# The last gathered row of an encoder layer in two halves, with fill products ahead of it and a shorter last normalisation

## What was changed

Half of the columns of a value row means 256 of each quarter's 512, and the host now lays out each row of `peer_v` so that all first halves come before all second halves. The 31 value rows before the last still come as whole rows of 8 KB. The last one comes as two gathers of 128 x 4 KB, with row numbers 2*id and 2*id+1 (`half_row`, made by VectorE between two dot products). Every row is now weighed in eight products of 256 columns, four into the first 256 columns of bank 2 and four into those of bank 4; the last row's two halves have a wait and a mark of their own. After each of the value rows with k = 26 to 30 TensorE does two further products of 128 x 128 weights (`ident`) with 256 columns of `x_rep` into bank 6, which nothing reads. Statistics are taken of each half; the spread tile and the summed one have 48 columns and not 24. ScalarE takes the root straight from the variance, with epsilon as a bias. The gain is copied with a factor -0.5, by which the Newton step has three instructions and not four. (x - mean)*gain and the last multiply-add each come in two halves of 256 columns; SyncE stores the first half and ScalarE the second. The first norm keeps its operations under the name `first_norm`; of the diff that part and the new tiles and semaphores are left out.

```diff
@@ -440,6 +450,8 @@
     O_BANKS = (0, 1, 6, 7)
     X_BANKS = (0, 2, 4, 6)
     QUERY_BANK, QUERY_T_BANK, KEY_S_BANK = (3, 4), (5, 6), (7, 1)
+    V_BANKS, FILL_BANK = (2, 4), 6
+    FILLED_ROWS, FILLERS = 5, 2
     DIL_SCALE, DIFF_SCALE = DH ** -0.5, DIFF_DQ ** -0.5
 
     def token_rows(n):
@@ -460,8 +472,8 @@
 
                     sp.dma_start(keysT[:], keys_t).then_inc(keys_in, 16)
             sp.wait_ge(final_done, 1)
-            sp.dma_start(out, final[:]).then_inc(stored, 16)
-            sp.wait_ge(stored, 16)
+            sp.dma_start(out[:, 0:HALF_W], final[:, 0:HALF_W]).then_inc(stored, 16)
+            sp.wait_ge(stored, HALVES * 16)
 
 
         @block.gpsimd
@@ -489,6 +501,14 @@
                     pool.wait_ge(dotted, last + 1)
                 elif last >= PICKS:
                     pool.wait_ge(row_used, last - PICKS + 1)
+                if g == 2 * PICKS - 1:
+                    pool.wait_ge(half_ready, 1)
+                    v_halves = peer_v.rearrange("e (h c) -> (e h) c", h=HALVES)
+                    for i in range(HALVES):
+                        nc.gpsimd.indirect_dma_start(
+                            rows[g % ROW_SLOTS][:, i * HALF_D:(i + 1) * HALF_D], None, v_halves,
+                            bass.IndirectOffsetOnAxis(half_row[:, i:i + 1], 0)).then_inc(half_in[i], 16)
+                    continue
                 nc.gpsimd.indirect_dma_start(
                     rows[g % ROW_SLOTS][:], None, peer_u if g < PICKS else peer_v,
                     bass.IndirectOffsetOnAxis(pick_row[:, k:k + 1], 0)).then_inc(row_in[g % ROW_SLOTS], 16)
@@ -609,7 +629,10 @@
             nc.scalar.copy(mixT[:], bank[0][:].rearrange("p (i q) -> p i q", i=PER)).then_inc(o_copied, 1)
             for j in range(4):
                 act.wait_ge(gain_spread, j + 1)
-                nc.scalar.copy(gains[:, j, :], bank[2 + j][:]).then_inc(gain_out, 1)
+                if j == 2:
+                    nc.scalar.activation(gains[:, j, :], bank[2 + j][:], ACT.Copy, scale=-0.5).then_inc(gain_out, 1)
+                else:
+                    nc.scalar.copy(gains[:, j, :], bank[2 + j][:]).then_inc(gain_out, 1)
             act.wait_ge(h1_turned, 1)
             nc.scalar.copy(h1T[:], bank[2][:].rearrange("p (i q) -> p i q", i=PER)).then_inc(h1_copied, 1)
             for u in range(UNITS):
@@ -638,8 +661,11 @@
                 nc.scalar.activation(acts[:, k], pre[:, k], ACT.Gelu).then_inc(gelued, 1)
 
             nc.scalar.activation(root_in[:], gate_s[:, 0, 0:1], ACT.Sqrt)
-            act.wait_ge(wide_var, 2)
-            nc.scalar.activation(root[:, 0:1], rstd[:, 0, 0:1], ACT.Sqrt).then_inc(wide_root, 1)
+            act.wait_ge(eps_filled, 1)
+            act.wait_ge(last_mean, 1)
+            nc.scalar.activation(root[:, 0:1], meanvar[:, 0, 1:2], ACT.Sqrt, bias=eps[:]).then_inc(wide_root, 1)
+            act.wait_ge(final_done, HALVES)
+            act.dma_start(out[:, HALF_W:W], final[:, HALF_W:W]).then_inc(stored, 16)
 
 
         @block.vector
@@ -862,33 +888,54 @@
...
+                dve.wait_ge(wide_root, 1)
+                nc.vector.scalar_tensor_tensor(h1[:], h1[:], rstd[:, 0, 1:2], gains[:, 1, :],
+                                               ALU.mult, ALU.add).then_inc(h1_done, 1)
+
+            def last_norm(sums):
+
+                halves = [slice(i * HALF_W, (i + 1) * HALF_W) for i in range(HALVES)]
+                for i, b in enumerate(V_BANKS):
+                    dve.wait_ge(row_used, PICKS + i)
+                    n = step_of(nc.vector.bn_stats(last_stats[:, i, :], bank[b][:, 0:HALF_W]))
+                dve.wait_ge(chain.sem, n)
+                shape = [P, N, HALVES * 6]
+                nc.vector.tensor_tensor(last_spread[:], last_stats[:].rearrange("p h s -> p (h s)").unsqueeze(1)
+                                        .broadcast_to(shape),
+                                        cst[:, C_CHUNK:C_CHUNK + N].unsqueeze(2).broadcast_to(shape), ALU.mult
+                                        ).then_inc(wide_st, 1)
+                dve.wait_ge(wide_sum, 2)
+                nc.vector.bn_aggr(meanvar[:, 0, :], sums.rearrange("p (n s) -> p n s", n=HALVES * N)).then_inc(last_mean, 1)
+                dve.wait_ge(last_mean, 1)
+                step_of(nc.vector.tensor_scalar(rstd[:, 0, 0:1], meanvar[:, 0, 1:2], LN_EPS, None, ALU.add))
+                for c, b in zip(halves, V_BANKS):
+                    step_of(nc.vector.scalar_tensor_tensor(final[:, c], bank[b][:, 0:HALF_W], meanvar[:, 0, 0:1],
+                                                           gains[:, 2, c], ALU.subtract, ALU.mult))
+                dve.wait_ge(wide_root, 2)
+                done(nc.vector.reciprocal(root[:, 1:2], root[:, 0:1]))
+                done(nc.vector.scalar_tensor_tensor(root[:, 2:3], root[:, 1:2], rstd[:, 0, 0:1], root[:, 1:2],
+                                                    ALU.mult, ALU.mult))
+                done(nc.vector.scalar_tensor_tensor(root[:, 3:4], root[:, 2:3], 3.0, root[:, 1:2],
+                                                    ALU.subtract, ALU.mult))
+                for c in halves:
+                    nc.vector.scalar_tensor_tensor(final[:, c], final[:, c], root[:, 3:4], gains[:, 3, c],
+                                                   ALU.mult, ALU.add).then_inc(final_done, 1)
 
 
             wait_used(dve, O0 + KT - 1)
-            wide_norm(0, bank[1], h1, bank[0][:, 0:N * 6], h1_done)
+            first_norm(bank[1], bank[0][:, 0:N * 6])
 
 
             for u in range(UNITS):
@@ -963,11 +1010,17 @@
                                                pre[:, k:k + 1]).then_inc(dotted, 1)
                 if k == TOPK + 1:
                     coefficients(0)
+                if k == TOPK + 2:
+                    nc.vector.memset(eps[:], LN_EPS).then_inc(eps_filled, 1)
+                    for i in range(HALVES):
+                        n = step_of(nc.vector.tensor_scalar(half_id[:, i:i + 1], pick_id[:, UNITS - 1, TOPK - 1:TOPK],
+                                                            float(HALVES), float(i), ALU.mult, ALU.add))
+                    dve.wait_ge(chain.sem, n)
+                    nc.vector.tensor_copy(half_row[:], half_id[:]).then_inc(half_ready, 1)
             coefficients(1)
 
 
-            dve.wait_ge(row_used, PICKS)
-            wide_norm(1, bank[2], final, bank[3][:, 0:N * 6], final_done)
+            last_norm(bank[3][:, 0:N * HALVES * 6])
 
 
         @block.tensor
@@ -1330,14 +1383,31 @@
 
 
             pe.wait_ge(residual, 2)
-            nc.tensor.matmul(bank[2][:], ident, final[:], start=True, stop=False)
-            for k in range(PICKS):
+            for i, b in enumerate(V_BANKS):
+                nc.tensor.matmul(bank[b][:, 0:HALF_W], ident, final[:, i * HALF_W:(i + 1) * HALF_W], start=True, stop=False)
+
+            def weigh_half(k, i):
+
+                for n in range(N):
+                    c = i * HALF_D + n * HALF_W
+                    ins = nc.tensor.matmul(bank[V_BANKS[i]][n * OWN:(n + 1) * OWN, 0:HALF_W], spread_coef[:, k, :],
+                                           rows[(PICKS + k) % ROW_SLOTS][:, c:c + HALF_W], start=False, stop=k == PICKS - 1)
+                return ins
+
+            for k in range(PICKS - 1):
                 wait_row(pe, PICKS + k)
                 if k % TOPK == 0:
                     pe.wait_ge(coef_ready, k // TOPK + 1)
-                tiles_of_32(bank[2], spread_coef[:, k, :], rows[(PICKS + k) % ROW_SLOTS], False, k == PICKS - 1
-                            ).then_inc(row_used, 1)
-            sum_stats(1, bank[3][:, 0:N * 6])
+                for i in range(HALVES):
+                    ins = weigh_half(k, i)
+                ins.then_inc(row_used, 1)
+                if k >= PICKS - 1 - FILLED_ROWS:
+                    for _ in range(FILLERS):
+                        nc.tensor.matmul(bank[FILL_BANK][:, 0:HALF_W], ident, x_rep[:, 0:HALF_W], start=True, stop=True)
+            for i in range(HALVES):
+                pe.wait_ge(half_in[i], 16)
+                weigh_half(PICKS - 1, i).then_inc(row_used, 1)
+            sum_stats(1, bank[3][:, 0:N * HALVES * 6], last_spread)
 
 
 def kernel(x, ln_emb_g, ln_emb_b, w_in, dil_norm_g, lambda_q1, lambda_k1, lambda_q2, lambda_k2, subln_g, w_out,
@@ -1387,7 +1457,7 @@
         "ln_gains": a(np.stack([np.asarray(v)[0].reshape(N, W) for v in (ln1_g, ln1_b, ln2_g, ln2_b)], axis=1)),
         "keys_t": a(np.asarray(peer_sub_keys)[0].transpose(3, 0, 1, 2).reshape(P, 2 * PEER_HEADS, N_KEYS)),
         "peer_u": a(np.asarray(peer_u)[0]),
-        "peer_v": a(np.asarray(peer_v)[0]),
+        "peer_v": a(np.asarray(peer_v)[0].reshape(-1, N, HALVES, HALF_W).transpose(0, 2, 1, 3).reshape(-1, D)),
     }
     tokens = np.asarray(x)[0]
     in_maps = [{"x": a(tokens[core_order(c)]), "constants": shape_constants(c), **shared} for c in range(CORES)]
```

(26 more changed lines are left out.)

11 lines of the change are left out of this document (6 added, 5 removed).

## The program it belongs to

```python
def peer_ffn(h, w_query, sub_keys, expert_u, expert_v):
    ...
    top_s, pos = lax.top_k(cand, PEER_TOPK)
    idx = jnp.take_along_axis(cand_idx, pos, axis=-1)
    g = jax.nn.softmax(top_s, axis=-1)
    ...
    def block(args):
        xb, ib, gb = args
        u = expert_u[ib]
        a = gb.astype(xb.dtype) * jax.nn.gelu(jnp.einsum('tkd,td->tk', u, xb), approximate=False)
        return jnp.einsum('tk,tkd->td', a, expert_v[ib])
...
        ffn = peer_ffn(h, peer_w_query[l], peer_sub_keys[l], peer_u[l], peer_v[l])
        h = layer_norm(DEEPNORM_ALPHA * h + ffn, ln2_g[l], ln2_b[l])
```

## Where the time went without the edit

| | |
|---|---|
| Median of 3 runs | 478.39 us (477.94 to 478.57) |
| Profiled execution, device time | 478.08 us |
| Its slowest core (core 6), first to last instruction | 476.2 us |
| The other cores | 471.0 to 475.8 us |
| PE busy | 307.2 us (65%), 2618 products and 2618 weight loads |
| DVE busy | 158.5 us (33%) |
| ACT busy | 45.2 us (9%) |
| POOL busy | 93.6 us (20%) |
| DMA | 155.53 MB, mean 327 GB/s over the span |

### One profiled run, no edit

How to read it: one execution, slowest core, us unless ns; L and a number is a source line. 1 busy time by engine, 2 the same in 40 slices (tenths; PEclk the granted TensorE clock), 3 DMA queues, 4 the chain that set the end, 5 groups by cost and what they waited for, 6 DMA issues and landing times.

```text
span 476.2 us, 5982 instructions; the slowest of 8 cores (471.0 to 476.2 us)
## 1 busy us (share of the span) xinstructions
PE 307.2 (65%) x2618; PEld 130.4 (27%) x2618; DVE 158.5 (33%) x323; ACT 45.2 (9%) x110; POOL 93.6 (20%) x75
## 2 busy tenths in 40 slices
PE   5699999999999999989685331000000465656663
PEld 1244435655658555522232010000000000000000
DVE  2822055313132111120206019999996200000002
ACT  1201112111221100030010011000000100000000
POOL 0100000000000000000002722888886222200000
PEclk9999999999999999968788555555555555555556
DMA  7999999999999899999999999999999999999991
GB/s 222 268 345 345 341 348 332 349 317 343 331 341 348 303 319 337 340 347 343 346 343 338 321 332 348 341 345 338 343 334 323 349 331 338 343 347 344 337 353 54
DMA packets 21807, 155.53 MB, mean 327 GB/s; under 512 B 2434, under 2 KB 2690, under 8 KB 2962
## 3 DMA queue, kind: packets, MB, share of 16 engines
q1 hardware_dynamic: 12096, 87.30, 54.4%
q0 software_dynamic: 9216, 67.11, 41.2%
q10 hardware_dynamic: 468, 0.72, 0.8%
HBM read 154.86 MB, written 0.26 MB: 326 GB/s over the span
## 4 chain that ended last, share of the span: by engine, by line
PE 42%; DMA 15%; another core or an unknown queue 12%; POOL 9%; DVE 4%; issue 2%; ACT 2%; ACTq 0%; SPq 0%
PE bank L978 12%; DMA rows<-peer_v,pick_row 10%; POOL rows L492 9%; PE bank L1138 7%; PE bank L1204 6%; DMA ring<-w_query 5%; PE bank L1105 5%; PE bank L1230 3%; PE bank L1037 3%; PE bank L984 2%; PE bank L1249 1%; PE bank L1145 0%; ACT qw L544 0%; PE bank L1292 0%
## 5 line engine op out<-in xcount | busy, mean ns | idle before, releaser
L978 PE MATMUL bank<-rows,spread_coef 128*32 128x512 f32 x256 | 61.9, 1060 | 110.5 <-DMA rows<-peer_v,pick_row 110.5
L962 DVE CUSTOM_DVE_ANT_0 rows<-rows,x_rep 128x2048 f32<-128x2048 f32 x32 | 71.3, 2287 | 4.4 <-DMA rows<-peer_u,pick_row 4.3
L492 POOL DMA_INDIRECT rows<-peer_v,pick_row x32 | 46.5, 1454 | 39.2 <-PE bank L978 27.7
L492 POOL DMA_INDIRECT rows<-peer_u,pick_row x32 | 43.9, 1370 | 49.9 <-DVE pick_row L937 40.7
L978 PEld LDWEIGHTS bank<-rows,spread_coef 128*32 128x32 f32 x256 | 6.5, 141 | 165.8 <-DMA rows<-peer_v,pick_row 165.8
L867 DVE BATCH_NORM_STATS2 wide_stats<-bank 128x6 f32<-128x512 f32 x2 | 1.4, 699 | 120.8 <-PE bank L978 120.8
L478 POOL TENSOR_TENSOR rms<-rms,mhalf 128x4 f32<-128x4 f32 x1 | 1.0, 1013 | 187.0 <-DVE rms L859 187.0
L1306 PE MATMUL bank<-ring,h1T 128*32 128x256 f32 x256 | 22.1, 503 | 16.0 <-DMA ring<-w_query 12.8
L1027 PE MATMUL bank<-ring,hT 128*128 128x512 f32 x64 | 32.0, 647 | 0.0
L1204 PE MATMUL bank<-probsT,h 128*128 128x512 f32 (+2 forms) x76 | 31.6, 545 | 0.0
L1138 PE MATMUL bank<-hT,qwT_even 128*128 128x256 f32 x96 | 25.8, 393 | 0.0
(11 more groups left out here) (168 smaller groups left out, 255.6 us busy)
## 6 DMA issues: line engine op xcount, KB each, us to landing
ring<-w_q SPq DMA_DIRECT2D x16, 1024.0 KB, 27.9
ring<-w_v SPq DMA_DIRECT2D x16, 1024.0 KB, 24.8
ring<-w_out SPq DMA_DIRECT2D x16, 1024.0 KB, 9.4
ring<-w_query SPq DMA_DIRECT2D x16, 1024.0 KB, 19.6
ring<-w_k SPq DMA_DIRECT2D x12, 1024.0 KB, 32.7
ring<-w_k_rot SPq DMA_DIRECT2D x4, 1024.0 KB, 25.0
h<-x SPq DMA_DIRECT2D x2, 1024.0 KB, 9.4
keysT<-keys_t SPq DMA_DIRECT2D x1, 1024.0 KB, 12.9
```

Of the source, the lines that this page charges most:

```text
L492: nc.gpsimd.indirect_dma_start(rows[g % ROW_SLOTS][:], None, peer_u if g < PICKS else peer_v, bass.IndirectOffsetOnAxis(pick_row[:, k:k + ...
L962: nc.vector.tensor_tensor_reduce(u_rows[:], u_rows[:], x_rep[:], 1.0, 0.0, ALU.mult, ALU.add, pre[:, k:k + 1]).then_inc(dotted, 1)
L978: ins = nc.tensor.matmul(out_bank[n * OWN:(n + 1) * OWN, :], stationary, tile[:, n * W:(n + 1) * W], start=start, stop=stop)
```

## Timing with the edit

The kernel needs nearly the same time, 0.22% less.

The changed kernel takes 477.16 us (median of 20 runs), the kernel before 478.17 in the 20 runs beside them. The ratio is 0.9978 with a 95% interval of 0.9971 to 0.9985: 1.05 us less, where I had forecast 1.5. In some executions the cores of one die, or of both, run at a lower clock for the whole kernel; ratios leave these executions out, and means over cores leave out the cores of those dies.

A forecast was written before the change was run, and what follows sets the result against it. The prediction took DMA traffic of 155 MB plus the tail after the last byte as the bound. Its eight tail steps summed to -1.48 us, from 478.39 to 476.9 us; forecast 476.6 to 477.4, 8-in-10 range 475.9 to 478.2.

The forecast's parts named there:

- first rival: TensorE's clock stays at 1.2 GHz in the last rows and the fills become the bound: 480.8 us; chance 0.07.
- the third: Rival: clock rises and falls again between rows; 479.2 us, or 477.3 if it falls only after the fills; chance 0.07.
- (1): Products after the last gather: only the second half remains, at the high clock, 0.64 us and not 1.93; -1.29 us.
- (3): Spread, sum and aggregation of the statistics handle 24 more columns: +0.08 us.
- (4): Subtraction of the mean in two pieces costs one further piece: +0.13 us.
- (5): Newton step of the root has one instruction less: -0.21 us.
- (6): Last multiply-add in two pieces, for the second store: +0.13 us.
- (7): Output in two stores, the first issued about 0.4 us ahead: -0.25 us.
- fourth rival: Pieces give back their saving: stores in each other's way, two engine instructions dearer; 477.7 us, chance 0.11.
- (8): Landing of the last row's second half, with more gather pieces and two more instruction blocks: +0.20 us, bounds 0 and +1.3.
- Second rival: Halves land later than the whole row did: 477.9 us with +1.0, 478.9 with the whole 2.0 us; chance 0.12.

The follow-up runs named there:

- f1: Kernel before plus only two fill products behind each of value rows k = 26 to 30; ratio 1.0002 to the kernel before.
- e4: Changed kernel without the ten fill products; ratio 0.9969 to the kernel before.
- f2: Kernel before plus five small unused products behind each of value rows k = 1 to 25; ratio 1.0023 to the kernel before.
- e3: Changed kernel with the last value row in one whole gather; median 478.68 us, kernel before 478.75, only two executions that count.
- e2: Changed kernel plus five small unused products behind each of value rows k = 1 to 25; ratio 0.9984 to the kernel before.
- the version with 21 blocks: Changed kernel with the 31 earlier value rows in 512-column products and one statistics instruction; run twice, ratios 0.9967 and 1.0002 to the kernel before.
- e1: Changed kernel with the 31 earlier value rows in 512-column products and one statistics instruction, first run; ratio 0.9967 to the kernel before.

## Afterwards

### Why the forecast held, and where it did not

The forecast of 476.9 us (measured 477.16) had the sign, the mechanism and most of the size. The time is nearer than the gain (0.26 us off, and 0.43), by luck: the forecast started from 478.39, and the kernel before stood at 478.17 beside the changed one. By its steps:

- **Clock.** Right. It is up during k = 27 and was forecast from k = 28. The first rival (it stays at 1.2 GHz) is out, and so is the third on the profiled changed kernel, though f1's core 5 shows that a row 2.4 us late brings it about. The Trainium skill's rule on oscillation ("TensorE: Matmul & The Clock Gate"), that short bursts between waits for DMA start cold, agrees with the rows at 0.50 before and with this core; the waits of 0.90 and 1.35 us that the fills leave open didn't bring the clock down on the changed kernel.
- **(1) Last products.** -1.29 forecast, -1.14 measured over 8 cores, 0.64 us each half. But fills and halving overlap: the fills alone bring 0.8 of it (2.3 to 1.5 in f1, core 5 left out), the halving alone 0.8 (2.3 to 1.5 in e4), both together only 1.1. The forecast priced the two together and had not asked what either would do alone.
- **(2) Statistics** 0.43 for 0.70: -0.27, right. **(3)** was too low: spread +0.03, sum +0.02 (0.42, has 0.40), aggregation 0.38 and not 0.27, together +0.16 and not +0.08. The slope per column came from streams of 256 and 512 columns and missed that the aggregation pays over 4 ns for each of 24 more. Against that, the forecast was worked out on core 6, where the sum ran at the high clock already, and left out a gain on the others: before, it takes 0.62 us on five of the eight cores, in the changed kernel 0.66 on one and 0.42 on seven, in the mean -0.09. With it the steps (2) to (7) as measured add up to the -0.55 of the table. **(4) Subtraction in pieces:** 0 and not +0.13, since the next step doesn't wait for its end. **(5)** -0.21, right (reciprocal at 472.45, last piece at 473.08: 0.63 for 0.84). **(6)** 0.88 for 0.75: +0.13, right. **(7) Store:** from the issue to the end of the span 2.2 us, where it was 2.4: -0.25 was right, and the stores are not in each other's way. With it the fourth rival is out. ScalarE's root with a bias takes 0.30 and not 0.20 and ends at 471.95, still under the subtraction.
- **(8) Landing.** This is the step that failed: +0.20 forecast, about +0.65 measured. The cause I had (two more blocks in the instruction queue), and 0.65 lies within my bounds of 0 and +1.3. The reason for the low value was wrong: "15 of 16 engines aren't" the one that lands last. f2 prices the two blocks at +0.67 in the core mean and +1.1 in the time. My reading, which no run tests, is that a block doesn't have to meet the last engine at the last row: it takes its 0.9 us from one engine anywhere in a stretch in which all engines are the bound, and that engine then trails the others. How exactly it reaches the last row isn't shown: on cores 1, 3, 5 and 7 the block stood right ahead of the last packets, on the other four the last engine was another than that of the last block.
- **Second rival.** Its result (a landing over 3 us behind row 30) is seen, its cause isn't: e3 has the same with a whole row. The fixed cost of about 2.0 us that the Trainium skill ("DMA: Bandwidth & Descriptors", the anatomy of one DMA) gives each DMA doesn't come on top between queued gathers here: the second half's products end 1.1 us after the last packet, of which 0.64 are products.

Still open are the missing price of two further blocks in e2, e4's time, and whether the version with 21 blocks is faster than the changed kernel (0.10 +- 0.19 us side by side).

### What to carry to other kernels

Where the DMA engines are the bound, count instructions as traffic. 500 products and loads more, two blocks of 16 KB among 155 MB, cost the kernel before 0.67 +- 0.18 us though they lie in TensorE's idle time; that every block has this price is not shown. What is saved behind the last byte counts in full; before one halves something to start on it earlier, it is worth asking whether the first part can start as soon as it is there: on core 6 of the changed kernel and core 0 of e1 it waited for the fills. On eight cores the time is that of the slowest, with a scatter of its own; parts of a change worth under 0.5 us are better read from the mean of the cores or from the timeline.

### What the runs showed of the chip

- An instruction block of 16 KB held one DMA engine for 0.92 us (from 466.05 on core 1; the mean of the blocks under the last 20 MB is 0.9 to 1.2 us, by run), and from 466.10 to 466.95 no other packet started. 16 KB in 0.92 us is 18 GB/s, a little under a sixteenth of the 335 to 340 GB/s of all. Blocks of an engine that does next to nothing (ScalarE's, 8 KB) came with a longer core mean as well: +0.37 +- 0.16 and +1.09 +- 0.19 us for three and six.
- Behind row 26 and its fills, worked without a pause from 452.27 on core 1, the granted clock rose from 0.50 to 1.00 (2.4 GHz) while row 27 ran. Before, with 58.9 us of products in 96 us, and in f2, with 68.5 us, it was 0.50 and 0.52 in the mean over those 96 us.
- The aggregation of 48 columns from the accumulator takes 0.38 us and of 24 columns 0.27; the statistics of 256 columns take 0.43 and of 512 0.70.
